# PEER layer: 320 instead of 384 tokens through the dense pass, 192 gather their experts' rows, and the half tile's two gate parts share one stationary operand

**Profile.** How to read it: one execution, slowest core, us unless ns; L and a number is a source line. 1 busy time by engine, 2 the same in 40 slices (tenths; PEclk the granted TensorE clock), 3 DMA queues, 4 the chain that set the end, 5 groups by cost and what they waited for, 6 DMA issues and landing times. The chain is left out here.

```text
span 2927.0 us, 36201 instructions
## 1 busy us (share of the span) xinstructions
PE 2688.1 (92%) x12848; PEld 2209.3 (75%) x12848; DVE 2092.0 (71%) x3739; ACT 1341.1 (46%) x2079; POOL 673.0 (23%) x519
## 2 busy tenths in 40 slices
PE   4899989999899999999999969989899699999994
PEld 3656767567777999999999957867777588888883
DVE  4656657979777777777878766455534699988994
ACT  3225542246533333333333334442333488878883
POOL 2300022410033444343434411000000311222210
PEclk8999999999999999999999979999999799999997
DMA  7730011435699988889888832223221799999993
GB/s 232 266 107 1 30 60 59 153 137 215 250 336 337 327 283 290 288 286 314 304 306 306 310 131 89 87 77 110 73 106 36 248 407 378 373 371 374 363 360 129
DMA packets 266047, 651.65 MB, mean 223 GB/s; under 512 B 48292, under 2 KB 109476, under 8 KB 264616
## 3 DMA queue, kind: packets, MB, share of 16 engines
q1 hardware_dynamic: 218584, 481.96, 46.4%
q0 software_dynamic: 46448, 142.67, 14.7%
q10 hardware_dynamic: 864, 25.17, 2.1%
HBM read 617.09 MB, written 57.74 MB: 231 GB/s over the span
## 5 line engine op out<-in xcount | busy, mean ns | idle before, releaser
L3213 ACT ACTIVATE ex_w_hi<-expert_raw 128x1024 fp32r<-128x1024 f32 x384 | 375.2, 1073 | 42.0 <-DMA expert_raw<-in_w 20.1
L1937 PE MATMUL bank<-v_hi,peer_w_hi 128*128 128x512 f32 x768 | 300.6, 391 | 11.3 <-issue 8.0
L3259 DVE TENSOR_TENSOR ex_w_lo<-expert_raw,ex_w_hi 128x1024 fp32r<-128x1024 f32 x256 | 296.3, 1219 | 8.9 <-ACT ex_w_hi L3213 7.7
L1937 PE MATMUL bank<-v_hi,peer_w_lo 128*128 128x512 f32 x768 | 300.5, 391 | 0.0
L1937 PE MATMUL bank<-v_lo,peer_w_hi 128*128 128x512 f32 x768 | 300.5, 391 | 0.0
L1985 ACT ACTIVATE v_hi<-v_in 128x1024 fp32r<-128x1024 f32 x128 | 130.3, 1054 | 346.5 <-PE bank L1937 319.5
L1912 POOL DMA_INDIRECT got_rows<-in_u_rows,diff x128 | 193.5, 1512 | 301.1 <-DVE got_rows L2010 263.3
L1925 PE MATMUL bank<-h_hi,u_hi 128*128 128x384 f32 x768 | 257.2, 335 | 0.8 <-DVE u_lo L2003 0.8
L1925 PE MATMUL bank<-h_hi,u_lo 128*128 128x384 f32 x768 | 257.1, 335 | 0.0
L1925 PE MATMUL bank<-h_lo,u_hi 128*128 128x384 f32 x768 | 256.9, 334 | 0.0
L1912 POOL DMA_INDIRECT got_rows<-in_expert_v,diff x128 | 182.5, 1426 | 244.2 <-DVE peer_acc L2015 204.2
(11 more groups left out here) (516 smaller groups left out, 6213.3 us busy)
## 6 DMA issues: line engine op xcount, KB each, us to landing
expert_raw<-in_w SPq DMA_DIRECT2D x384, 512.0 KB, 6.7
v_in<-in_expert_v SPq DMA_DIRECT2D x128, 512.0 KB, 6.0
u_in<-in_u_tiles SPq DMA_DIRECT2D x96, 512.0 KB, 4.2
ada_in<-in_w_ada SPq DMA_DIRECT2D x48, 512.0 KB, 5.1
gates_by_key<-spread ACTq DMA_DIRECT2D x6, 4096.0 KB, 12.6
gate_in<-gates_by_key SPq DMA_DIRECT2D x384, 64.0 KB
ring<-in_w_in SPq DMA_DIRECT2D x11, 2048.0 KB, 9.4
early_u<-in_u_tiles SPq DMA_DIRECT2D x32, 512.0 KB, 3.8
```

Source lines behind the costliest of these rows:

```text
L1937: last = pe.matmul(g.bank[2 + o][:, :], x[:, par, e, i * P:(i + 1) * P], v[par][:, e, c], start=(first and n == 0), stop=(final and n == 3 ...
L3213: act.activation(hi[kind][:, c, :], raw_piece(raw, u * PIECES + c), ACT.Copy).then_inc(s["r_hi"], 1)
L3259: dve.tensor_tensor(lo[which][:, c, :], raw_piece(raw, u * PIECES + c), hi[which][:, c, :].bitcast(F32), ALU.subtract).then_inc(s["r_lo"], 1)
```

**Timings so far.**

- time, median of 3 (lowest, highest): 2928.64 us (2923.94, 2938.06)
- profiled execution: time, span: 2928.75 us, 2927.0 us
- busy: PE, weight load, DVE, ACT, POOL: 92%, 75%, 71%, 46%, 23%
- moved by DMA: 651.65 MB, mean 223 GB/s
- HBM read, written: 617.09 MB, 57.74 MB

**Reference program.**

```python
def peer(h, w_query, sub_keys, expert_u, expert_v):
    ...
    q = (xt @ w_query).reshape(T, PEER_HEADS, 2, PEER_HALF)
    s = jnp.einsum('thpd,pkd->thpk', q, sub_keys).astype(jnp.float32)
    s_top, i_top = lax.top_k(s, K)
    ...
    best, pos = lax.top_k(cand, K)
    eidx = jnp.take_along_axis(cand_idx, pos, axis=-1)
    g = jax.nn.softmax(best, axis=-1)
    def one_block(args):
        xb, ib, gb = args
        u = expert_u[ib]
        a = jax.nn.gelu(jnp.einsum('thkd,td->thk', u, xb).astype(jnp.float32), approximate=False)
        w = (gb * a).astype(expert_v.dtype)
        return jnp.einsum('thk,thkd->td', w, expert_v[ib])
```

**Patch.** The third token tile is halved. Its first 64 tokens stay dense, so the dense width is 320. Its last 64 tokens gather: with 128 picks each they make 64 more index columns over 128 partitions (a token's first 64 picks on one partition, the other 64 on a second one), so 192 rows a partition are gathered from each table instead of 128; their inputs are laid out twice, and a second accumulator half takes their sums. In `down` the half tile's high and low gate parts stand side by side as one 128-column stationary operand, multiplied with both parts of `v`: 4 products instead of 6 a bank and round, all four products of parts are taken there, and the halves are added at the close by matmuls with a folding matrix. The spread makes 5 blocks instead of 6. Of the 32 early keys 22 instead of 20 come in `choose_experts`, 10 instead of 12 in the spread. `HALFWAY` is round 37 instead of 38.

Cut to its core (the flips of the gathered tokens' inputs move into the spread; the remaining lines follow from the sizes):

```diff
...
-DENSE_T = 3 * P
+HALF_T = P // 2
+FULL_TILES = 2
+DENSE_T = FULL_TILES * P + HALF_T
 ROWS_TILE = 3
 PICKS = PH * TOPK
-EARLY_RANKING, EARLY_BEFORE, EARLY_CHOOSING, EARLY_SPREADING = 2, 6, 20, 12
+HALF_PICKS = PICKS // 2
+ROWS = PICKS + HALF_PICKS
+EARLY_RANKING, EARLY_BEFORE, EARLY_CHOOSING, EARLY_SPREADING = 2, 6, 22, 10
 EARLY = EARLY_CHOOSING + EARLY_SPREADING
...
                 dve.tensor_tensor(gate[:], gate[:], inv[:].unsqueeze(3).to_broadcast([P, TT, PH, TOPK]), ALU.mult).then_inc(s["h_gate"], 1)
-                dve.scalar_tensor_tensor(rows_at, key[:, 0, ROWS_TILE].rearrange("p h k -> p (h k)"), float(PK),
+                dve.scalar_tensor_tensor(half_at[:, :], key[:, 0, FULL_TILES].rearrange("p h k -> p (h k)"), float(PK),
+                                         key[:, 1, FULL_TILES].rearrange("p h k -> p (h k)"), ALU.mult, ALU.add).then_inc(s["h_half"], 1)
+                dve.scalar_tensor_tensor(rows_at[:, 0:PICKS], key[:, 0, ROWS_TILE].rearrange("p h k -> p (h k)"), float(PK),
                                          key[:, 1, ROWS_TILE].rearrange("p h k -> p (h k)"), ALU.mult, ALU.add)
                 dve.wait_ge(s["h_gate"], 1)
-                dve.tensor_copy(rows_gate, gate[:, ROWS_TILE].rearrange("p h k -> p (h k)"))
+                dve.tensor_copy(rows_gate[:, 0:PICKS], gate[:, ROWS_TILE].rearrange("p h k -> p (h k)"))
+                dve.wait_ge(s["h_half"], 1)
+                dve.tensor_copy(rows_at[HALF_T:P, PICKS:ROWS], half_at[HALF_T:P, HALF_PICKS:PICKS])
+                dve.tensor_copy(rows_gate[HALF_T:P, PICKS:ROWS], gate[HALF_T:P, FULL_TILES, PH // 2:PH].rearrange("p h k -> p (h k)"))
+                dve.wait_ge(s["h_moved"], 1)
+                dve.tensor_copy(rows_at[0:HALF_T, PICKS:ROWS], g.bank[3][0:HALF_T, 0:HALF_PICKS])
+                dve.tensor_copy(rows_gate[0:HALF_T, PICKS:ROWS], g.bank[3][0:HALF_T, HALF_PICKS:PICKS])
...
                         pe.wait_ge(s["h_gate"], 1)
-                    for i in range(DENSE_T // P):
+                    for i in range(FULL_TILES + 1):
                         last = pe.transpose(g.bank[n][:, i * P:(i + 1) * P], src[:, i].rearrange("p h k -> p (h k)"), g.ident[:, :])
                     last.then_inc(s["h_flipped"], 1)
+                pe.wait_ge(s["h_half"], 1)
+                pe.matmul(g.bank[3][0:HALF_T, 0:HALF_PICKS], g.ident[:, HALF_T:P], half_at[:, 0:HALF_PICKS], start=True, stop=True)
+                pe.matmul(g.bank[3][0:HALF_T, HALF_PICKS:PICKS], g.ident[:, HALF_T:P], gate[:, FULL_TILES, 0:PH // 2].rearrange("p h k -> p (h k)"),
+                          start=True, stop=True).then_inc(s["h_moved"], 1)
...
+            def flip(pe, b):
+
+                if b == 2:
+                    pe.wait_ge(s["i_twice"], 1)
+                if b >= 2:
+                    pe.wait_ge(s["i_hrows"], b - 1)
+                for k in range(4):
+                    at = b % 2 * 4 + k
+                    rows = g.ht[:, at, ROWS_TILE * P:T] if b < 2 else twice[:, at, :]
+                    last = pe.transpose(g.bank[6 + b % 2][:, k * P:(k + 1) * P], rows, g.ident[:, :])
+                last.then_inc(s["i_flip"], 1)
+
             @block.tensor
...
     Q = PK // GT
-    DT = DENSE_T // P
-    NO = 2 * DT
+    NO = 2 * (FULL_TILES + 1)
     RINGS = 6
...
     NB = DENSE_T // GB
-    HALFWAY = EQ + (Q - EQ) * 6 // 13
+    HALFWAY = EQ + (Q - EQ) * 5 // 11
+    A_STEP = 2
...
         if q < EQ:
-            return 2 * (q + 1)
+            return A_STEP * (q + 1)
         if q < HALFWAY:
-            return 2 * EQ - (-(PICKS - 2 * EQ) * (q - EQ + 1) // (HALFWAY - EQ))
-        return PICKS - (-PICKS * (q - HALFWAY + 1) // (Q - HALFWAY))
+            return A_STEP * EQ - (-(ROWS - A_STEP * EQ) * (q - EQ + 1) // (HALFWAY - EQ))
+        return ROWS - (-ROWS * (q - HALFWAY + 1) // (Q - HALFWAY))
     with ExitStack() as ctx:
...
         gel_in = sb("gel_in", [P, 2, GT, DENSE_T])
-        w_hi, w_lo = sb("peer_w_hi", [P, 2, GT, DENSE_T], F32R), sb("peer_w_lo", [P, 2, GT, DENSE_T], F32R)
-        h_rows = sb("h_rows", [P, D])
+        w_hi = sb("peer_w_hi", [P, 2, GT, DENSE_T], F32R)
+
+        w_parts = sb("peer_w_parts", [P, 2, GT, DENSE_T + HALF_T], F32R)
+        w_lo, w_both = w_parts[:, :, :, 0:DENSE_T], w_parts[:, :, :, FULL_TILES * P:DENSE_T + HALF_T]
+        h_rows = opening.h_rows
         v_hi.append(sb("v_hi1", [P, GT, D], F32R))
...
         got = sb("got_rows", [P, RINGS, D])
-        dots = sb("row_dots", [P, PICKS])
-        row_gel = sb("row_gel", [P, PICKS])
-        row_w = sb("row_w", [P, PICKS])
+        dots = sb("row_dots", [P, ROWS])
+        row_gel = sb("row_gel", [P, ROWS])
+        row_w = sb("row_w", [P, ROWS])
         names = "j_g0 j_g1 j_e0 j_e1"
         rings = " ".join(f"j_row{n}" for n in range(RINGS))
-        with stage(nc, names + " j_zero j_uhi j_ulo j_vhi j_vlo j_a j_gelu j_w j_whi j_wlo j_o "
-                   "j_flip j_hrows j_used j_rgel j_rw " + rings) as (block, s):
+        with stage(nc, names + " j_zero j_uhi j_ulo j_vhi j_vlo j_a j_gelu j_w j_whi j_wboth j_wlo j_o "
+                   "j_used j_rgel j_rw " + rings) as (block, s):
             def last_gates(eng):
-                eng.wait_ge(opening.gates_stored[1], 16 * (NB // 2))
+                eng.wait_ge(opening.gates_stored[1], 16 * ((NB + 1) // 2))
...
             def _(pool):
-                pool.memset(acc[:, :], 0.0).then_inc(s["j_zero"], 1)
+                pool.memset(acc[:, :, :], 0.0).then_inc(s["j_zero"], 1)
                 last_gates(pool)
-                for n in range(2 * PICKS):
+                for n in range(2 * ROWS):
                     if n >= RINGS:
                         pool.wait_ge(s["j_used"], n - RINGS + 1)
-                    table = a["u_rows"] if n < PICKS else a["expert_v"][0]
+                    table = a["u_rows"] if n < ROWS else a["expert_v"][0]
                     pool.indirect_dma_start(out=got[:, n % RINGS, :], out_offset=None, in_=table,
-                                            in_offset=bass.IndirectOffsetOnAxis(ap=rows_at[:, n % PICKS:n % PICKS + 1], axis=0)
+                                            in_offset=bass.IndirectOffsetOnAxis(ap=rows_at[:, n % ROWS:n % ROWS + 1], axis=0)
                                             ).then_inc(s[f"j_row{n % RINGS}"], 16)
...
                 pe.wait_ge(s["j_wlo"], (q + 1) * GT)
+                pe.wait_ge(s["j_wboth"], (q + 1) * GT)
                 pe.wait_ge(s["j_vlo"], (q + 1) * GT)
...
                     n = 0
-                    for e in range(GT):
+                    for e in range(GT if i == FULL_TILES else 0):
+
+                        for v in (v_hi, v_lo):
+                            last = pe.matmul(g.bank[2 + o][:, :], w_both[:, par, e, :], v[par][:, e, c],
+                                             start=(first and n == 0), stop=(final and n == 2 * GT - 1))
+                            n += 1
+                    for e in range(GT if i < FULL_TILES else 0):
                         for x, v in ((w_hi, v_hi), (w_hi, v_lo), (w_lo, v_hi)):
...
                         act.activation(w_hi[:, q % 2, e, :], w[:, e, :], ACT.Copy).then_inc(s["j_whi"], 1)
+                        act.activation(w_parts[:, q % 2, e, DENSE_T:DENSE_T + HALF_T], w[:, e, FULL_TILES * P:DENSE_T], ACT.Copy).then_inc(s["j_wboth"], 1)
                         if EQ <= q < Q - 1:
...
                     if q == HALFWAY - 1:
-                        act.wait_ge(s["j_used"], PICKS)
+                        act.wait_ge(s["j_used"], ROWS)
                         act.activation(row_gel[:, :], dots[:, :], ACT.Gelu).then_inc(s["j_rgel"], 1)
...
                 dve.wait_ge(s[f"j_row{n % RINGS}"], 16 * (n // RINGS + 1))
-                if n < PICKS:
-                    dve.scalar_tensor_tensor(row, row, 1.0, h_rows[:, :], ALU.mult, ALU.mult,
+                part = n % ROWS // PICKS
+                if n < ROWS:
+                    dve.scalar_tensor_tensor(row, row, 1.0, h_rows[:, part, :], ALU.mult, ALU.mult,
                                              accum_out=dots[:, n:n + 1]).then_inc(s["j_used"], 1)
                 else:
-                    k = n - PICKS
+                    k = n - ROWS
                     dve.wait_ge(s["j_used"], n)
-                    dve.scalar_tensor_tensor(acc[:, :], row, row_w[:, k:k + 1], acc[:, :], ALU.mult, ALU.add).then_inc(s["j_used"], 1)
+                    dve.scalar_tensor_tensor(acc[:, part, :], row, row_w[:, k:k + 1], acc[:, part, :], ALU.mult, ALU.add).then_inc(s["j_used"], 1)
...
                 dve.wait_ge(s["j_zero"], 1)
-                dve.wait_ge(s["j_hrows"], 2)
                 for q in range(Q):
...
         ss, rms, rs = (ctx.enter_context(nc.sbuf_tensor(n, [P, TT], F32)) for n in ("fin_ss", "fin_rms", "fin_rs"))
-        with stage(nc, "k_gain k_dve k_sum k_sq k_root k_end") as (block, s):
+        halves = ctx.enter_context(nc.sbuf_tensor("dense_halves", [P, D], F32))
```

(72 more changed lines are left out.)

**Forecast.** It took the steady rounds as bounded between VectorE (17.5 us, +48) and full DMA queues (18.4 us, +93): +72, then -26 spread, -5 earlier rounds, -5 products before the spread, +5 close, sum +41: 2,970 us, between 2,910 and 3,012.

**After the run.**

| | before | changed |
|---|---|---|
| time, median (lowest, highest) | 2928.81 us (2923.94, 2938.06), 4 runs | 2960.68 us (2959.36, 2965.69), 4 runs |
| span of the profiled execution | 2927.0 us | 2957.6 us |
| moved by DMA | 651.65 MB | 708.30 MB |

A forecast was written before the change was run, and what follows sets the result against it.

The forecast's parts named there:

- TensorE needs at most 15.7 us a round: Steady rounds: with 4 of 84 matmuls gone and 48 narrowed, TensorE needs at most 80 x 0.196 = 15.7 us, from 16.5.
- VectorE's round will be 17.5 us, 48 us more in all: 48 steady rounds: 7.3 gathered rows a round instead of 4.7 make VectorE's round 17.5 us, 48 us more in all.
- 18.4 us with the queues full: Steady rounds: 3.84 MB of rows and 2.43 MB of the rest take 18.4 us of DMA, 93 us more in all.
- the middle: Steady rounds: a loss between VectorE's 48 us and the full queues' 93 us, taken as +72 us.
- The spread gives 26 us: Spread: 80 groups instead of 96, at 1.6 us of VectorE a group, -26 us.
- The earlier rounds -5: Sixteen rounds before the steady ones: they carry fewer bytes, -5 us.
- the close +5: Close: folding the halves costs +5 us.
- the products before the spread -5: Before the spread: narrower products, -5 us.
- The strongest way to the other side: Steady rounds: faster packets and no VectorE waits on ScalarE give 16.3 us, 2,890 us; faster by over 0.5%: chance 0.17.

**Why the prediction was right, and where its reasons were not.**

**Slower, and by how much.** The forecast was +41 us, the measurement +32. The main cause is VectorE's work on the extra rows. The change gives VectorE 7.3 gathered rows a round to work through instead of 4.7, 1.15 us for a dot product and 1.37 for a weighted sum, and its chain becomes the longest: 17.3 us a round with weighted sums, with hardly a wait for DMA in it, where TensorE had set 16.3 in the mean before. With 64 of the 192 rows left out the kernel took 2,788.7 us instead of 2,960.7; with the operations on a row cut to half its columns, and every byte still moved, 2,891.2. The 69 us lost in the 48 rounds have two parts. With eight row buffers instead of six, where VectorE waits for no row, the rounds took 812.1 us, 29 more than before the change: that is VectorE's longer chain. The other 40 went with two more buffers: they were waits for rows that six could not hold ready, 37.6 us in the changed kernel's trace.

**"TensorE needs at most 15.7 us a round."** Right, and with room: without the extra rows it ran without a gap, 14.3 us a round. The 384-column matmuls of `up` followed each other every 0.173 us, the 320-column ones every 0.146. The whole gain on TensorE lies off the path in the changed kernel: with the half tile's gate parts multiplied one by one (four matmuls more a round) it took 2,957.7 us, no different.

**"VectorE's round will be 17.5 us, 48 us more in all."** Right in its mechanism, and the bound that holds, but too large in sum. It took 1.35 us for every row. That fits the rounds with weighted sums, 17.28 us, whose wait on TensorE's pace went as the sum assumed, and in which halving the gathers' bytes, with the DMA share down from 97 to 76%, changed nothing. A dot product takes 1.15 us only: rounds with seven or eight of them last 15.8 or 16.9 us once no row is waited for. The mean of both kinds is 16.9 us, 29 us more over 48 rounds and not 48.

**"18.4 us with the queues full; I take the middle."** This is the step that failed, though the middle (70.5 by its own numbers, put at 72) lay close to the 69 measured. The forecast set a second pace beside VectorE's, the round's bytes over the rate at which the queues seemed full (93 us more in all), and took the middle of 48 and 93. But with eight row buffers instead of six they moved 385 GB/s in the rounds with dot products, against 350, and with VectorE's row work halved 393. A busy share of 97% was no limit. What did hold the rounds with dot products, 18.2 instead of 16.4 us, was something the forecast had not named: the depth of the row buffers. The changed kernel works its rows in one burst at the end of a round, seven or eight in a round with dot products where there had been four or five. The six in the buffers last 6.9 us; the seventh is asked for when the first has been used, and a row takes 6.3 us in the median from issue to landing. A timeline of the changed kernel shows a burst that began at 1,111.77 us, GpSimd's gather after its first row, and the seventh row:

```profile
1113.27 1.69 POOL L1958 DMA_INDIRECT got_rows<-in_u_rows,diff  x1 [4.65 <-DVE got_rows L2057]
...
1117.50 1.22 DVE L2057 SCALAR_TENSOR_TENSOR got_rows<-got_rows,h_rows 128x1024 f32<-128x1024 f32 x1
1118.65 0.08 DVE L2057 DVE_READ_ACCUMULATOR got_rows<-got_rows,h_rows 128x1 f32 x1
1119.94 1.23 DVE L2057 SCALAR_TENSOR_TENSOR got_rows<-got_rows,h_rows 128x1024 f32<-128x1024 f32 x1 [1.21 <-DMA got_rows<-in_u_rows,diff]
```

VectorE waited 36 us for such rows in all. Weighted sums hide it, being slower and mostly seven to a round. With eight buffers the kernel took 2,924.6 us, 0.9995 of before (0.9981 to 1.0008): two more buffers remove a loss as large as the change's 32 us, and without it the change comes out even, the 29 us of VectorE's longer chain and 4 in the rounds with `down` only eating most of the 39 won before the rounds. That the forecast came close is luck: a VectorE term 19 us too large and a limit of the queues that wasn't there stood in for a wait that it didn't name.

The Trainium skill, on the page "HBM Reference", section "Specifications (TRN2)", says that a core streaming alone measures well above its share of about 358 GB/s of the memory's rate; the 385 and 393 GB/s of these runs agree, and the 350 of the changed kernel was no such wall.

**"The spread gives 26 us."** It gave 34: 16 of 96 groups fall away, and the spread with what stands between it and the first round went from 186.7 to 152.8 us. The rate of 1.6 us a group was read from a window without a gap; over the whole stage a group took 1.70 before and 1.65 in the changed kernel, 31 us in all, and the rest between the last group and the first round is 2 to 3 us shorter.

**"The earlier rounds -5, the close +5, the products before the spread -5."** 0, 0 and -5 (the last by the stage's length alone; no run takes it apart). The 16 rounds with `down` only didn't shorten although TensorE had fewer matmuls, for they are held by the queues: with the gathered bytes halved they took 125.5 instead of 138.1 us. The close's folding matmuls, 1,756.7 to 1,760.4 us, run while VectorE works on other tiles.

**"The strongest way to the other side, 2,890 us: packets move faster when more gathers queue."** They do move faster, 385 GB/s, once there are buffers for them, and the kernel then took 2,924.6 us; but VectorE's rounds with weighted sums remain at 17.3 us and not 16.3.

**What to carry to other kernels.**

When work moves from the engine that sets the pace to one that is 78% busy, work out the second engine's whole round with its fixed waits, since its idle time is partly the first engine's pace and partly its own handshakes, and compare the two before counting any gain. A high busy share of the DMA engines is no proof that they are full: take half the bytes away, or deepen the buffers, and see whether the rate moves. Work done in bursts needs as many buffers as rows are used up in one landing time; with more rows in a burst the same ring of buffers can turn from ample into a wait.

**What the runs showed of the hardware.**

The DMA engines' busy share is near its top before their rate is exhausted: 0.97 at 333 GB/s in the 110 us after 820 us of the kernel before, 0.97 at 350 in the changed kernel, and in the same kernel with other waits 1.01 at 385 and 1.03 at 393. The median time from issue to landing of a gather was 4.4 us for half rows (256 KB) at a share of 76 to 79%. For whole rows (512 KB) it was 6.3 us at 97%, 6.5 at 99 to 103% with VectorE's row work halved, 6.7 at 95% without the extra rows, and 7.3 with eight buffers. So the size and the number in flight show in it, and the share between 95 and 103% doesn't.

TensorE's granted clock is lower in the rounds in which it has to wait. In the changed kernel it was idle for 2.7 us before one `up`; its 320-column matmuls then follow about every 0.146 us at first, after eight of them every 0.266, and from the 22nd on every 0.146 again. The stretch of those 48 matmuls and the `down` behind it (columns as in the earlier trace rows):

```profile
1505.30:1514.00 8.70, 8.61 (x48) 8.61 (x49) 8.18 (x8) 2.12 (x2) 5.15 (x4) 0.80 1.00 359
1514.10:1521.00 6.90, 6.90 (x32) 5.70 (x32) 5.37 (x8) 2.29 (x6) 4.14 (x3) 1.00 0.97 343
```

The granted clock is 0.80 in the first, a mixture of its two levels of 1.2 and 2.4 GHz, and 1.00 in the second; 48 matmuls took 8.7 us where 48 times 0.146 are 7.0. It costs nothing here, as TensorE isn't the one that is waited for (58 us more work for it left the time as it was), but it makes TensorE look busier than its work is. In the windows in which it never waits (370 us of the kernel before, 366 us without the extra rows) the clock is 1.00.

An in-place weighted sum of 1,024 columns takes 1.37 us when seven follow each other (9.61 us), a dot product of the same width 1.15, although the single instructions are listed with 1.28 and 1.22. Each weighted sum waits in the program for the one before it, whose result it reads, and the dot products don't; that this is why the one kind starts later than its listed length and the other earlier is likely, but no run here takes the wait away.
